# The first two units' scores moved ahead of the last projection work in two attention layers

**Profile.** The page is one execution under the profiler, slowest core; times in us unless marked ns, Lnnn a source line. Parts: engine busy times, 40 slices in busy tenths (PEclk is TensorE's granted clock), DMA queues, the critical chain, the costliest instruction groups (busy, mean ns, idle before and its releaser), DMA issues.

```text
span 2371.3 us, 43858 instructions
## 1 busy us (share of the span) xinstructions
PE 2320.6 (98%) x17972; PEld 2102.2 (89%) x17972; DVE 1781.7 (75%) x1950; ACT 1004.3 (42%) x1209; POOL 6.4 (0%) x14
## 2 busy tenths in 40 slices
PE   9999999999999899999999999999989999999999
PEld 8999899989998799999999999998776998877998
DVE  4885787768856798898988889895554877655876
ACT  4434310044355476676766767673153100232000
POOL 0000000000000000000000000000000000000000
PEclk9999999999999999999999999999989999999999
DMA  5333355533334599998989889894502455321544
GB/s 210 108 121 113 143 185 188 187 122 118 126 108 159 206 348 337 348 341 320 366 320 348 332 331 363 325 343 181 184 36 72 179 193 179 140 72 72 195 179 157
DMA packets 68622, 495.23 MB, mean 209 GB/s; under 512 B 7600, under 2 KB 7728, under 8 KB 9120
## 3 DMA queue, kind: packets, MB, share of 16 engines
q1 hardware_dynamic: 67088, 485.57, 55.2%
q0 software_dynamic: 1424, 8.05, 0.9%
HBM read 492.54 MB, written 1.05 MB: 208 GB/s over the span
## 4 chain that ended last, share of the span: by engine, by line
PE 87%; DVE 8%; ACT 2%; issue 2%; DMA 1%; DVEq 0%; ACTq 0%; SPq 0%
PE wide L359 30%; PE wide L1140 21%; PE wide L1139 21%; PE wide L948 2%; PE wide L1236 1%; PE wide L1446 1%; DMA ring<-in_weights 1%; PE wide L1432 1%; PE wide L1219 1%; DVE ring_more_lo L2640 1%; DVE ring_lo L2167 1%; DVE ring_lo L2732 1%; PE wide L1395 1%; PE wide L1429 0%; DVE ring_hi L2638 0%
## 5 line engine op out<-in xcount | busy, mean ns | idle before, releaser
L359 PE MATMUL wide<-ring_hi,xe_hi 128*128 128x256 f32 x1088 | 313.1, 288 | 8.4 <-DVE ring_more_lo L2640 8.4
L1140 PE MATMUL wide<-ring_hi,xe_lo 128*128 128x256 f32 x1088 | 306.8, 282 | 0.0
L359 PE MATMUL wide<-ring_hi,hT_hi 128*128 128x512 f32 x664 | 262.3, 395 | 2.3 <-DVE ring_lo L2732 2.3
L1140 PE MATMUL wide<-ring_hi,hT_lo 128*128 128x512 f32 x664 | 261.9, 394 | 0.0
L2640 DVE TENSOR_TENSOR ring_more_lo<-ring_more,ring_hi 128x2048 fp32r<-128x2048 f32 x96 | 219.1, 2290 | 40.9 <-ACT ring_hi L1876 39.6
L359 PE MATMUL wide<-xT_hi,ring_hi 128*128 128x256 f32 x864 | 243.2, 281 | 3.5 <-DVE ring_lo L2732 1.8
L359 PE MATMUL wide<-mix_xT_hi,mix_hi 128*128 128x256 f32 x816 | 238.6, 292 | 5.4 <-DVE ring_lo L2167 2.8
L1140 PE MATMUL wide<-xT_hi,ring_lo 128*128 128x256 f32 x864 | 242.8, 281 | 0.0
L1139 PE MATMUL wide<-xT_lo,ring_hi 128*128 128x256 f32 x864 | 242.5, 281 | 0.0
L2640 DVE TENSOR_TENSOR ring_lo<-ring,ring_hi 128x2048 fp32r<-128x2048 f32 x96 | 219.8, 2289 | 23.6 <-ACT ring_hi L1876 23.1
L1140 PE MATMUL wide<-mix_xT_hi,ring_lo 128*128 128x256 f32 x832 | 234.4, 282 | 0.0
(11 more groups left out here) (493 smaller groups left out, 5208.6 us busy)
## 6 DMA issues: line engine op xcount, KB each, us to landing
ring<-in_weights SPq DMA_DIRECT2D x316, 1024.0 KB, 4.8
ring_more<-in_weights SPq DMA_DIRECT2D x120, 1024.0 KB, 6.6
xT<-in_weights SPq DMA_DIRECT2D x24, 1024.0 KB, 6.9
ln_row<-in_ln_rows POOLq DMA_DIRECT2D x4, 1024.0 KB, 5.2
x_tm<-in_x SPq DMA_DIRECT2D x1, 1024.0 KB, 5.5
qkT<-in_mem POOLq DMA_DIRECT2D x1, 1024.0 KB, 5.3
out<-x_tm SPq DMA_DIRECT2D x2, 512.0 KB, 2.7
cst<-in_consts SPq DMA_DIRECT2D x1, 1009.5 KB, 11.6
```

The lines of the kernel that those rows point to most:

```text
L359: ins = self.pe.matmul(out, lhsT, rhs, start=start, stop=stop)
L1140: return pe.matmul(out, lhsT[1], rhs[0], start=False, stop=stop)
```

**Timings so far.**

| | before |
|---|---|
| median of 3 runs | 2371.1 us |
| the profiled execution | 2373.07 us, its span 2371.3 us |
| TensorE matmul busy | 2320.6 us, 98% |
| VectorE busy | 1781.7 us, 75% |
| ScalarE busy | 1004.3 us, 42% |
| share of the last-ending chain on TensorE | 87% |
| DMA, mean | 209 GB/s |

**Task.**

```python
# layer 0 of the second block
h = rmsnorm(x, attn_norm[0])
q, kc, vc, ks, vs, kw, vw, q_mem, gl = jnp.split(h @ a_w_in[0], A_SPLITS, axis=-1)
# 12 heads of 64 in 3 groups: compressed, selected and window attention, gated and added
p_c = masked_softmax(jnp.einsum('bgrqd,bgcd->bgrqc', q_b, k_c) * scale, m_c)    # 15 compressed keys
p_s = masked_softmax(jnp.einsum('bgrqd,bgqkd->bgrqk', q_b, k_g) * scale, m_s)
p_w = masked_softmax(jnp.einsum('bgrqd,bgkd->bgrqk', q_b, k_b) * scale, m_w)
out = g_b[..., 0:1] * o_c + g_b[..., 1:2] * o_s + g_b[..., 2:3] * o_w
o_mem = memory_attention(q_mem, mem_kv, ...)                                      # 4 heads
x = x + jnp.concatenate([o_main, o_mem], axis=-1) @ a_w_out[0]

# layer 1: 8 slots of 3 dilated groups over shared keys and values, and the memory's 4 heads
k_s, v_s = jnp.split(rmsnorm(x, kv_norm) @ w_kv_shared, 2, axis=-1)
q, q_mem = jnp.split(h @ b_w_in[0], [B_Q], axis=-1)
# each layer then: x = x + squared_relu_mlp(rmsnorm(x, mlp_norm[layer]), w_up[layer], w_down[layer])
```

**Patch.** In both layers the scores of units 0 and 1 are issued first. Behind them come, in layer 0, the compressed scores and the turn of the last group; in layer 1, the second token tile of the last panel and the turn of the last group. The last turn goes to one of the banks of the projections. The first two units wait for one turned copy fewer, the third for all. VectorE does the last heads' norm (layer 0) and the compressed scores' maxima after the first two units' maxima, and the compressed weights two steps later. ScalarE does its share (`beside`) after the second unit's exponentials; in layer 0 the root of the last heads' norm stands behind three turned copies, in layer 1 a small exponential is put in ahead of the attention.

```diff
+            def project_tile(n, tt, src=xT):
+                for kb in range(KB):
+                    ins = mm(bank[4 + n % 2][:, tt * PC:(tt + 1) * PC], src[:, kb, tt * P:(tt + 1) * P],
+                             panels.held[:, kb * PC:(kb + 1) * PC], start=(kb == 0), stop=(kb == KB - 1))
+                if tt == TT - 1:
+                    ins.then_inc(S["attn_proj"], 1)
...
-            def turn_heads(l, ready, groups):
+            def turn_heads(l, ready, groups, into=None):
...
-                    if e >= 4:
+                    if e >= 4 and into is None:
                         pe.wait_ge(S["turnq_act"], e - 3)
...
-                            ins = pe.transpose(bank[e % 4][:, (2 * i + tt) * P:][:, 0:P], items[tt][2 * g + i], ident)
+                            ins = pe.transpose(bank[e % 4 if into is None else into][:, (2 * i + tt) * P:][:, 0:P], items[tt][2 * g + i], ident)
...
                         pe.wait_ge(S["score_exp"], q - 1)
-                    else:
-                        pe.wait_ge(S["turnq_act"], sum(TURNS[:l + 1]))
+                    if u <= n0 + 2:
+                        pe.wait_ge(S["turnq_act"], sum(TURNS[:l + 1]) - (u < n0 + 2))
...
                 for n in range(n_units + 3):
                     if n < n_units:
                         scores(n0 + n)
+                    if n == 1:
+                        last_panel = sum(PANELS_ATTN[:l + 1]) - 1
+                        if l == 0:
+                            compress_scores()
+                        else:
+                            project_tile(last_panel, 1)
+                        pe.wait_ge(S["attn_read"], last_panel)
+                        turn_heads(l, 6, ((9,), (8,))[l], 4 + (last_panel + 1) % 2)
                     if 0 <= n - 2 < n_units:
                         transposed(n0 + n - 2)
...
                     turn_heads(0, 5, (3, 4, 5))
-                    pe.wait_ge(S["turnq_act"], 7)
-                    compress_scores()
-                    turn_heads(0, 6, (9,))
...
                     turn_heads(1, 5, (4, 5))
-                    project_tokens(1, n_proj + 10)
-                    turn_heads(1, 6, (8,))
+                    panels.take()
+                    pe.wait_ge(S["attn_read"], n_proj + 9)
+                    project_tile(n_proj + 10, 0)
...
                 for n in range(n_units + 1):
                     if n < n_units:
                         exps(n0 + n)
+                    if n == 1:
+                        beside()
                     if n >= 1:
                         turned(n0 + n - 1)
...
                     panel(12)
-                    head_std(0, 4)
...
                     turned_heads((3, 4, 5))
-
+                    head_std(0, 4)
                     act.activation(coef[:], proj[:, :, 2176:2212].rearrange("p t (h b) -> p b h t", b=3), ACT.Sigmoid).then_inc(S["nsa_gates"], 1)
-                    turned_heads((9,))
-                    act.wait_ge(S["cmp_s"], 1)
-                    act.activation(cmp_s[:], cmp_s[:], ACT.Exp, scale=SCALE).then_inc(S["cmp_e"], 1)
+
+                    def beside():
+                        turned_heads((9,), 5)
+                        act.wait_ge(S["cmp_s"], 1)
+                        act.activation(cmp_s[:], cmp_s[:], ACT.Exp, scale=SCALE).then_inc(S["cmp_e"], 1)
...
                     turned_heads((4, 5))
-                    panel(10)
-                    turned_heads((8,))
-                attend(l)
+                    act.activation(stat[:, 62:63], cst[:, 0:1], ACT.Exp)
+
+                    def beside():
+                        panel(10)
+                        turned_heads((8,), 4)
+                attend(l, beside)
...
                     if l == 0 and n == 1:
+                        norm_turn(0, 4)
+                        compress_scores()
+                    elif l == 0 and n == 3:
                         compress_weights()
...
                     compress_keys()
+                    compress_values()
                     norm_squares(0, 4)
-                    compress_values()
-                    norm_turn(0, 4)
-                    compress_scores()
```

More of the change, by code:

```diff
@@ L1290, in moe_pe @@
                 pe.wait_ge(S["acc_read"], 2 * n_items + 3)
+            def project_tile(n, tt, src=xT):
[4 more added lines that the diff above has]
+                    ins.then_inc(S["attn_proj"], 1)
             def project_tokens(n_panels, n0, src=xT):
                 for n in range(n0, n0 + n_panels):
-                    w = panels.take()
+                    panels.take()
                     if n >= 2:
@@ L1299, in project_tokens @@
                     for tt in range(TT):
[L1300 to L1303, removed]
-            def turn_heads(l, ready, groups):
+                        project_tile(n, tt, src)
+            def turn_heads(l, ready, groups, into=None):
                 items = [turn_items(l, tt) for tt in range(TT)]
@@ L1959, in head_std, with turned_heads @@
                 act.wait_ge(S["qk_std"], made.next("qk_std"))
-            def turned_heads(groups):
+            def turned_heads(groups, out_of=None):
                 for g in groups:
@@ L1965, in turned_heads, with attend @@
                     act.wait_ge(S["turnq_mm"], e + 1)
-                    act.activation(qkT[:, 2 * g:2 * g + 2, :], bank[e % 4][:].rearrange("p (i t) -> p i t", i=2), ACT.Copy).then_inc(S["turnq_act"], 1)
+                    act.activation(qkT[:, 2 * g:2 * g + 2, :], bank[e % 4 if out_of is None else out_of][:].rearrange("p (i t) -> p i t", i=2), ACT.Copy).then_inc(S["turnq_act"], 1)
                 act.wait_ge(S["turnq_act"], e + 1)
-            def attend(l):
+            def attend(l, beside):
                 n0 = len(units(0)) * l
```

**After the run.** The edit hardly moved the run time (-0.22%).

Over 20 executions the kernel after took 2368.36 us (median; 2363.62 to 2374.11). The kernel before, run 20 times beside it, took 2373.99 us, 2.9 us more than the median of its three first runs. The ratio is 0.9978, 95% interval 0.9971 to 0.9985: 5.2 us faster, between 3.6 and 6.9 (the two medians differ by 5.6 us).

A forecast was written before the change was run, and what follows sets the result against it. TensorE was taken to set the pace at both places. Layer 0's 4.7 us, layer 1's 2.6 and 0.7 for clock sum to 8.0, taken as 7.5 us: predicted 2363.6 us, range 2360.0 to 2367.0.

The forecast's parts named there:

- Layer 1, the earlier start: Layer 1's attention: third unit's scores start near 2108.2 us, against 2110.81, exponentials no longer awaiting the table load: 2.6 us.
- Layer 1, the clock: Layer 1: less TensorE idling gives back some of the time run at granted clock 0.50 (1.2 GHz), guessed at 0.7 us.
- Layer 0, 4.7 us: Head of layer 0's attention: first two units' scores ahead of the compressed scores, and later compressed weights, gain 4.7 us.
- my own start times: Head of layer 0's attention: third unit's scores start at 1748.5 to 1749.8, against 1753.01.
- compressed weights out of the way: Layer 0's attention: the next softmax no longer has the compressed weights ahead of it, so the gain was taken as 4.7 us.
- the gain should last: Behind the reordered places, TensorE's own work bounds both attentions and the MLPs, so the 7.5 us gain should last.
- The way to the other side: Layer 0: late norm and turn at clock 0.50 leave third scores no earlier, values await late compressed weights: 2373 us.

The follow-up runs named there:

- run 20: Not a run label but a count: the unchanged kernel before, run 20 times beside the kernel after, took 2373.99 us.

**Why the direction was right, and layer 0's share wrong.**

Two stretches are compared here. Layer 0's runs from TensorE's turns (transposes) of heads ahead of the attention proper to the layer's residual sum, and layer 1's from its last group of 64 projection records in the chain that ended last to the turns of its output.

**The main cause: the gain is layer 1's.** With layer 1's part of the change alone the kernel took 0.9977 of its former time (0.9968 to 0.9987), 5.5 us less, and layer 1's stretch shrank from 76.65 to 71.71 us; the whole change has 0.9978 (0.9971 to 0.9985), 5.2 us less. With layer 0's part alone it was 0.9997 (0.9988 to 1.0007). I had forecast 7.5 us, most of it in layer 0: the sum was 4.7 us there and 3.3 us in layer 1, taken down from 8.0 to 7.5.

**Layer 1, the earlier start: right.** I said that the third unit's scores start near 2108.2 us and not at 2110.81, because the first two units' softmax runs under half of the last panel and its table load is done before. They started at 2108.18: 2.6 us, as forecast. Two edits share this: the order, and the small exponential that moves the table load of 1.28 us from 2108.23 to 2097.60 us. By my estimate from these rows up to 1.3 us could come from the table load alone; neither was run without the other.

**Layer 1, the clock: right in kind, too small.** I guessed 0.7 us for the part that ran at 1.2 GHz. Behind the 4.25 us wait the scores took 1.65 us and the transposes 2.93; after the change 0.94 and 1.60. The stretch shrank by 4.94 us, so the clock gave 2.3. With nothing moved, and 8 extra matmuls put into that wait, it shrank by 2.32 us: this share is the clock's. In two of four profiled executions with the new order, the two with extra matmuls in layer 0, the clock fell for a while after all, and the stretch took 73.3 us and not 71.7; on the mean of the four layer 1's part is worth 4.2 us.

**Layer 0, 4.7 us: this is the step that failed.** The order did what I said: the third unit's scores came 11.96 us behind the opening turns and not 16.27, which is 4.3 us and within the 3.2 to 4.5 us of my own start times. The rest, up to 4.7 us, I had put down to compressed weights out of the way, and it did not come: the third unit's transposes were 3.97 us earlier. Above all I measured against one execution in which the 48 compressed-score records took 4.93 us, nearly all at half the clock. In two other executions with layer 0 untouched they took 2.86 and 2.94 us, behind the same wait of 1.70 us. Layer 0's stretch took 94.4 and 94.7 us in those, and 96.3 in the one that I read; with the new order it took 92.4 us where the clock held at the tail. That makes 2.0 to 2.3 us, and 4.0 only against the execution that I took for the rule.

**Layer 0, "the gain should last": failed.** I argued that TensorE's own work bounds what follows, so that nothing would be given back. In the profiled execution of the kernel after, the clock fell behind the 1.27 us wait at the tail: the last values took 6.93 us and not 3.68, 13.5 us ran at a granted clock of 0.52, and layer 0's stretch took 97.46 us, longer than before. With layer 0's part alone the same instructions, behind a wait of 1.26 us, took 3.68 us, so the new order does not always bring the fall, and nothing else bounds the tail. Whether it brings it more often is open: the fall came in one of two profiled executions with the new order and the wait left in, and in none of four with the old order. The whole-run ratio of layer 0's part, 0.7 us faster with an interval that holds zero, is what is left on average. The Trainium skill, "TensorE: Matmul & The Clock Gate", Part 1 ("What's actually happening"), calls the number of matmuls that run at the lower clock from a kernel's start "run-variable", with 6, 11 or 14 of them in one and the same kernel. The 4.93, 2.86 and 2.94 us of the same instructions show such a variation in the middle of a kernel.

**The absolute time.** The measured 2368.36 us lies 1.4 us above my range. The base was the median of three runs, 2371.1 us; over 20 runs the same kernel has 2373.99. Of the 4.8 us between forecast and result, the base makes 2.9, and the gain, 7.5 against a difference of medians of 5.6, makes 1.9. Either alone would have left the result inside the range.

**The way to the other side** was that the last heads' norm, put behind two maxima, would hold the third scores back until their old time. It does hold TensorE, for 3.03 us, but the scores still start 4.3 us earlier against the opening turns. It did not come about.

**What stays open.** The extra matmuls in layer 1's wait made the whole run 5.5 us faster (3.1 to 7.6), as much as layer 1's part of the change, while layer 1's stretch shows 2.3. And extra matmuls in layer 0's waits did nothing in the old order (ratio 1.0006, 0.9996 to 1.0015; 9 us at a clock of 0.62 all the same), but in the new order the clock stayed at 1.00 in layer 0, and the kernel took 0.9961 (0.9949 to 0.9973). Whether that is the filling or a lucky execution, one profile each can't tell.

**What to carry to other kernels.**

When work is reordered around short waits of TensorE, price two things apart: the start that moves, which the waits gave to a tenth of a microsecond in layer 1 here, and the clock behind the wait, whose fall nearly doubled what followed. Behind layer 1's wait of 4.25 us it fell in each of three profiles, behind waits of 1.26 to 1.27 us at layer 0's tail in one of six. Before taking the cost of a stretch from one trace, look at its granted clock: a group at 0.5 can be one outcome of several, and the gain measured against it the best case. A gain of some microseconds in a kernel whose executions spread over six to ten needs many runs of the kernel before as well, since three runs gave a base that was 2.9 us off.

**What the runs showed of the hardware that was not expected.**

- The same 48 matmul records, in the same place behind the same idle time of 1.70 us, took 4.93, 2.86 and 2.94 us in three executions.
- The clock also fell where TensorE was all but busy: with extra matmuls in the waits of the old order's head, the stretch of 9 us that was granted 0.62 began behind 2.0 us in which it was busy 2.00 us.
- The spread of the executions goes with the clock: of the 20 runs of the kernel after, the fastest (2363.62 us) had a mean granted clock of 0.991 and the slowest (2374.11 us) 0.986.
